# Decoder block on eight cores: dummy matmuls at the start, a product moved from GpSimd to VectorE, constants in one transfer

**Trace summary.** One profiled execution on the slowest core, in us unless ns is written; L12 is line 12 of the kernel. 1 busy time (PEld: TensorE's weight loads), 2 busy tenths in 40 slices (PEclk: granted clock), 3 DMA queues, 4 the chain that ended last, 5 costly groups with the idle time before them and its releaser, 6 DMA issues.

```text
span 788.1 us, 8523 instructions; the slowest of 8 cores (763.5 to 788.1 us)
## 1 busy us (share of the span) xinstructions
PE 618.1 (78%) x3518; PEld 247.9 (31%) x3518; DVE 182.2 (23%) x447; ACT 102.3 (13%) x196; POOL 115.1 (15%) x169
## 2 busy tenths in 40 slices
PE   5997999999999976999786666666666666666664
PEld 2653444444444343443332222222221111111112
DVE  3940278239209428010500000000000000000003
ACT  5611021221223111210300000000000000000001
POOL 4799533003300300000000000000000000000000
PEclk9999998878888887899899999999999999999998
DMA  8998976746987999999999999999999999999993
GB/s 263 342 333 263 316 202 216 228 157 209 283 275 259 301 322 346 338 341 335 343 344 338 333 346 344 341 339 331 342 344 341 328 345 346 345 344 320 348 343 115
DMA packets 47382, 241.30 MB, mean 306 GB/s; under 512 B 13968, under 2 KB 15536, under 8 KB 19696
## 3 DMA queue, kind: packets, MB, share of 16 engines
q1 hardware_dynamic: 43792, 237.52, 90.0%
q10 hardware_dynamic: 3088, 1.92, 1.0%
q0 software_dynamic: 464, 1.33, 0.6%
HBM read 237.86 MB, written 2.88 MB: 305 GB/s over the span
## 4 chain that ended last, share of the span: by engine, by line
DMA 55%; PE 34%; DVE 5%; POOL 4%; issue 1%; ACT 1%; ACTq 0%; SPq 0%; DVEq 0%; POOLq 0%
DMA w_raw<-wstream 50%; PE main L1017 16%; PE main L1010 11%; PE side L1122 2%; DMA u_by_block<-u_scratch 2%; DMA u_scratch<-u_stage 2%; DVE param L717 1%; PE side L1024 1%; DMA param<-params 1%; PE side L1112 1%; PE side L1150 0%; PE side L1160 0%; PE side L1147 0%; POOL pool_tmp L478 0%; PE side L1179 0%
## 5 line engine op out<-in xcount | busy, mean ns | idle before, releaser
L1017 PE MATMUL main<-w_raw,h_own 128*64 128x512 f32 x832 | 213.4, 641 | 61.7 <-DMA w_raw<-wstream 57.4
L1017 PE MATMUL main<-w_raw,relu_squared 128*64 128x512 f32 x512 | 125.6, 611 | 70.9 <-DMA w_raw<-wstream 70.2
L1010 PE MATMUL main<-h,w_raw 128*128 128x512 f32 (+1 forms) x320 | 139.2, 596 | 9.6 <-DMA w_raw<-wstream 9.5
L1017 PEld LDWEIGHTS main<-w_raw,h_own 128*64 128x64 f32 x832 | 59.7, 143 | 179.5 <-issue 154.6
L1010 PEld LDWEIGHTS main<-h,w_raw 128*128 128x128 f32 x320 | 63.2, 206 | 84.8 <-issue 72.9
L496 ACT ACTIVATE product_stage<-main 128x512 f32<-128x512 f32 x46 | 27.4, 597 | 436.7 <-PE main L1017 436.7
L1017 PEld LDWEIGHTS main<-w_raw,relu_squared 128*64 128x64 f32 x512 | 32.9, 137 | 162.0 <-DMA w_raw<-wstream 91.8
L492 POOL TENSOR_TENSOR relu_squared<-relu 128x256 f32<-128x256 f32 x16 | 9.8, 612 | 307.0 <-DVE relu L796 307.0
L850 DVE TENSOR_TENSOR out_by_gain<-side,gain 128x256 f32<-128x256 f32 x8 | 3.4, 420 | 217.1 <-ACT out_squares L585 217.1
L796 DVE SCALAR_TENSOR_TENSOR relu<-side,stats 128x256 f32<-128x256 f32 x16 | 6.8, 425 | 178.2 <-PE side L1024 178.2
L1024 PEld LDWEIGHTS side<-ident_twice,product_stage 128*64 128x64 f32 x736 | 31.1, 143 | 26.5 <-issue 24.1
(11 more groups left out here) (192 smaller groups left out, 433.4 us busy)
## 6 DMA issues: line engine op xcount, KB each, us to landing
w_raw<-wstream SPq DMA_DIRECT2D x216, 1024.0 KB, 32.5
x<-x_t SPq DMA_DIRECT2D x7, 512.0 KB, 15.5
w_raw<-wstream SPq DMA_DIRECT2D x4, 512.0 KB, 20.3
u_scratch<-u_stage SPq DMA_DIRECT2D x4, 512.0 KB, 12.5
u_by_block<-u_scratch SPq DMA_DIRECT2D x4, 512.0 KB, 9.3
c_padded<-c_pad ACTq DMA_DIRECT2D x4, 256.0 KB, 13.3
x<-x_t SPq DMA_DIRECT2D x2, 256.0 KB, 5.9
b_bar<-b_rows POOLq DMA_DIRECT2D x1, 512.0 KB, 9.8
```

What stands on the lines that cost most here:

```text
L1010: ins = mm(banks[m], w[:, c], H[:, k] if tokens is None else by_slot(H[:, k])[:, :, tokens], start=a and not (one_bank and m == 1), stop=z)
L1017: ins = mm(bank[OWN * i:OWN * i + OWN], x[:, k0 + i], w[:, BLK * i:BLK * i + BLK], start=first, stop=last)
```

**Old kernel.**

- time, median of 3 runs: 782.2 us (781.51 to 783.08)
- profiled execution, its own time: 789.92 us
- its span on the slowest core (763.5 to 788.1 us over the cores): 788.1 us
- TensorE matmul busy: 618.1 us (78%)
- VectorE, ScalarE, GpSimd busy: 182.2, 102.3, 115.1 us
- bytes moved by DMA: 241.30 MB
- chain that ended last: DMA 55%, PE 34%, DVE 5%, POOL 4%

**Reference program.**

```python
h = rms_norm(x, g_pre);  z = h @ w_in            # -> q | k | v | u | gate_attn | gate_ssm
o_attn = sliding_window_gqa_sinks(rope(q), rope(k), v, sinks)   # window 128
# S5 mixer: 64 groups x 16 channels, 64 complex states per group
dt = exp(log_dt); a = exp(lam*dt); coef = (a - 1) / lam
bb = coef * b                                     # complex: "B times coefficients"
xs = scan(a, bb @ u);  y = gelu(Re(c @ xs) + d*u)
zg = y @ w_glu;  o_ssm = zg[:, :1024] * sigmoid(zg[:, 1024:])
m = sigmoid(gate_attn) * (o_attn @ w_a) + sigmoid(gate_ssm) * (o_ssm @ w_s)
x = x + rms_norm(m @ w_out, g_post)
x = x + rms_norm(relu(rms_norm(x, g2) @ w_up)**2 @ w_down, g2_post)
```

**Patch.** TensorE first does 12 matmuls of the 128x128 tile of ones with itself, into a bank of `side` that nothing else uses yet. B times coefficients is done by VectorE in a new function `input_rows`, after `coefficients` and before `h_own` is copied; GpSimd waits for `bbar_ready`. Powers 9 to 16 are made by GpSimd after table 1 and no longer before it. The parameters come in one transfer instead of three, and identity, `ident_twice`, columns, mask and permutation in one transfer on SyncE's queue, issued after unit 1 of the weights, instead of five on GpSimd's queue at the start. The scores of the first four heads move from after unit 18 to after unit 20, and the last load of u for the own tokens three units later.

```diff
 PRE = (T - OWN) // L
 HEADS = N_Q // 2
 BLK = 512
+ONCE_AT = [0, P, P + OWN, P + OWN + 32, P + OWN + 32 + KEYS, P + OWN + 32 + KEYS + P]
+ONCE = ONCE_AT[-1]
 
 RING = 12
+WARM = 12
 HALF = 1024
 
 LOG2E = 1.4426950408889634
...
 U_READ_AT = [n + 1 for n in U_END]
 STORE_OFF = [1, 1, 5, 3]
 LOAD_OFF = [1, 8, 6, 6]
-UO_OFF = [2, 10, 7, 7]
+UO_OFF = [2, 10, 7, 10]
 UO_AT = [n + d for n, d in zip(U_END, UO_OFF)]
 TABLE_AT = [4, 6, 13, 15, 26, 27, 39, 43]
 V_AT = [9, 21, 35, 51]
...
 C_AT = [7] + [n + 1 for n in Y_AT[:3]]
 VT_AT = 16
 ROPE_AT = 18
-S_AT = [18, 29]
+S_AT = [20, 29]
 PT_AT = [24, 34]
 PV_AT = [33, 37]
 STAGES = 14
...
     T1 = at("chain_tmp", [PAIR_TILES * 2 * PRE], 136)
     KSH = at("k_shuffled", [KEYS], 136)
     QSH = at("q_shuffled", [HEADS, OWN], 137)
-    A = [at(f"param{k}", [ST], 136 + 0.125 * k) for k in range(12)]
+    A3 = at("params_in", [3 * ST], 136)
+    A = [A3[:, ST * k:ST * k + ST] for k in range(3)] + [at(f"param{k}", [ST], 136 + 0.125 * k) for k in range(3, 12)]
     R1 = at("chunk_sum1", [PAIR_TILES, 2 * CHUNKS], 139.5)
     R2 = at("chunk_sum2", [PAIR_TILES, 2 * CHUNKS], 139.9375)
     F = at("chunk_states", [PAIR_TILES, 2, CHUNKS], 140.375)
...
     OSP = at("o_ssm", [CT, OWN], 199)
     AP = at("relu_squared", [FF // P, OWN], 128)
 
-    IDENT = at("ident", [P], 202)
-    TWICE = at("ident_twice", [OWN], 202.5)
-    ONES = at("ones", [P], 202.75)
-    GAIN = at("gain", [4, KT], 203.25)
-    COLS = at("cols", [32], 203.5)
-    MASK = at("mask", [KEYS], 203.75)
-    VT = at("v_tok", [2, P], 204.5)
-    MX = at("softmax_max", [HEADS], 205.5)
-    NMX = at("softmax_neg_max", [HEADS], 205.5625)
-    SMK = at("softmax_sink", [HEADS], 205.625)
-    SES = at("softmax_exp_sink", [HEADS], 205.6875)
-    RS = at("softmax_sum", [HEADS], 205.75)
-    PERM = at("channel_order", [P], 205.875)
+    CONSTS = at("consts_in", [ONCE], 202)
+    IDENT, TWICE, COLS, MASK, PERM = (CONSTS[:, a:b] for a, b in zip(ONCE_AT, ONCE_AT[1:]))
+    ONES = at("ones", [P], 204.125)
+    GAIN = at("gain", [4, KT], 204.625)
+    VT = at("v_tok", [2, P], 204.875)
+    MX = at("softmax_max", [HEADS], 205.875)
+    NMX = at("softmax_neg_max", [HEADS], 205.9375)
+    SMK = at("softmax_sink", [HEADS], 206)
+    SES = at("softmax_exp_sink", [HEADS], 206.0625)
+    RS = at("softmax_sum", [HEADS], 206.125)
     RO = at("rstd_own", [OWN], 206.375)
     UD = at("u_own_by_d", [2, 2, OWN], 206.625)
     assert 207.625 * 1024 + base <= nc.sbuf_usable_end
...
                 window_tiles(k)
                 if k % 2:
                     unit(k // 2)
+                if k == 3:
+                    sp.dma_start(CONSTS[:], consts[:, 0:ONCE]).then_inc(consts_landed, 16)
             for n in range(4, N_UNIT):
                 unit(n)
                 if n in STORE_AFTER:
...
 
             tt = nc.gpsimd.tensor_tensor
             nc.gpsimd.memset(ONES[:], 1.0).then_inc(ones_set, 1)
-            pool.dma_start(COLS[:], cols).then_inc(cols_landed, 16)
-            pool.dma_start(IDENT[:], consts[:, 0:P]).then_inc(consts_landed, 16)
-            pool.dma_start(TWICE[:], consts[:, P:P + OWN]).then_inc(consts_landed, 16)
-            pool.dma_start(MASK[:], consts[:, P + OWN:P + OWN + KEYS]).then_inc(mask_landed, 16)
-            pool.dma_start(PERM[:], consts[:, P + OWN + 3 * KEYS + 2 * OWN:]).then_inc(consts_landed, 16)
 
 
             for k in range(KT // 2):
...
             powers(((2, 1, 1, 1), (3, 1, 2, 2), (5, 1, 4, 4)))
 
 
-            pool.wait_ge(b_landed, 16)
-            br, bi = BBAR[:, :, 0], BBAR[:, :, 1]
-            cr, ci = (A[k][:].unsqueeze(2).to_broadcast([P, ST, SSM_C]) for k in (2, 10))
-            b1, b2 = (AB[:, 2 * k:2 * k + 2].rearrange("p q r i c -> p (q r i c)").rearrange("p (s c) -> p s c", c=SSM_C)
-                      for k in range(2))
-            tt(b1, bi, ci, ALU.mult)
-            link(tt(b2, br, ci, ALU.mult))
-            tt(br, br, cr, ALU.mult)
-            link(tt(bi, bi, cr, ALU.mult))
-            tt(br, br, b1, ALU.subtract)
-            link(tt(bi, bi, b2, ALU.add))
-
-
+            pool.wait_ge(bbar_ready, 1)
             for c in range(CT):
-                if c == 1:
+                if c == 2:
                     powers(((15, 16, 1, 8), (14, 15, 1, 8), (12, 14, 2, 14), (9, 13, 3, 12)))
                 if c == 2:
                     powers(((22, 9, 1, 8), (21, 22, 1, 22), (19, 21, 2, 21), (17, 19, 2, 21)), signal_powers)
...
                 copy(ZS[:, j % 2], job_bank(j)).then_inc(block_read, 1)
 
             act.dma_start(GAIN[:], gains.rearrange("p (a k) -> p a k", a=4)).then_inc(gain_landed, 16)
-            for k in range(3):
-                act.dma_start(A[k][:], params[k]).then_inc(par_landed, 16)
+            act.dma_start(A3[:], params).then_inc(par_landed, 16)
             act.wait_ge(ones_set, 1)
             nc.scalar.activation(ZS[:, 0, 0:1], ONES[:, 0:1], ACT.Square)
             act.wait_ge(gain_landed, 16)
...
                 nc.vector.tensor_copy(PW[:, 0, 1], A[7][:])
                 nc.vector.tensor_copy(PW[:, 1, 1], A[6][:])
                 tt(A[10][:], A[10][:], A[11][:], ALU.mult).then_inc(coef_ready, 1)
+
+            def input_rows():
+
+                v.wait_ge(b_landed, 16)
+                v.wait_ge(coef_ready, 1)
+                br, bi = BBAR[:, :, 0], BBAR[:, :, 1]
+                cr, ci = (A[k][:].unsqueeze(2).to_broadcast([P, ST, SSM_C]) for k in (2, 10))
+                b1, b2 = (AB[:, 2 * k:2 * k + 2].rearrange("p q r i c -> p (q r i c)").rearrange("p (s c) -> p s c", c=SSM_C)
+                          for k in range(2))
+                tt(b1, bi, ci, ALU.mult)
+                link(tt(b2, br, ci, ALU.mult))
+                tt(br, br, cr, ALU.mult)
+                link(tt(bi, bi, cr, ALU.mult))
+                tt(br, br, b1, ALU.subtract)
+                tt(bi, bi, b2, ALU.add).then_inc(bbar_ready, 1)
+                v.wait_ge(bbar_ready, 1)
 
             def first_work(j):
 
...
             angles()
             decay()
             coefficients()
+            input_rows()
             v.wait_ge(h_ready, KT)
             nc.vector.tensor_copy(HP[:].rearrange("p m (i k) -> p m i k", i=L),
                                   H[:].rearrange("p m (i k) -> p m i k", i=L)[:, :, :, PRE:NB]).then_inc(hp_ready, 1)
...
                         ins = mm(side[d, 2, 0:256].rearrange("p (i t) -> p i t", i=4), VT[0:keys, a, d], PTB[0:keys, a, :, d],
                                  start=a == 0, stop=a == 1)
                 ins.then_inc(pv_done, 1)
+
+            pe.wait_ge(ones_set, 1)
+            for _ in range(WARM):
+                mm(side[:, 0, 0:P], ONES[:], ONES[:], start=True, stop=True)
 
             for n in range(N_UNIT):
                 half(2 * n)
...
```

More of the change, by code:

```diff
@@ L181, in inc, with build @@
         return self.n
-def build(nc, wstream, xT, x_own, gains, params, b_rows, c_pad, consts, cols, out):
+def build(nc, wstream, xT, x_own, gains, params, b_rows, c_pad, consts, out):
     u_dram = nc.dram_tensor("u_scratch", [CT, L, SSM_C, SSM_G // CT, NB], F32, kind="Internal").ap()
@@ L277, in build @@
         x_first_landed, sq_first = sem("x_first_landed"), sem("sq_first")
-        gain_landed, cols_landed, consts_landed, par_landed, b_landed = (
-            sem("gain_landed"), sem("cols_landed"), sem("consts_landed"), sem("par_landed"), sem("b_landed"))
+        gain_landed, consts_landed, par_landed, b_landed = (
+            sem("gain_landed"), sem("consts_landed"), sem("par_landed"), sem("b_landed"))
         ones_set, h_ready, hp_ready, sq_ready, sq_read = (
@@ L283, in build @@
         angle_ready, trig_ready, coef_ready = sem("angle_ready"), sem("trig_ready"), sem("coef_ready")
+        bbar_ready = sem("bbar_ready")
         pool_step, dve_step = sem("pool_step"), sem("dve_step")
@@ L288, in build @@
         uo_stored, uo_landed, ud_ready = sem("uo_stored"), sem("uo_landed"), sem("ud_ready")
-        c_landed, c_ready, rope_landed, mask_landed = sem("c_landed"), sem("c_ready"), sem("rope_landed"), sem("mask_landed")
+        c_landed, c_ready, rope_landed = sem("c_landed"), sem("c_ready"), sem("rope_landed")
         v_done, v_ready, ti_done, xs_ready = sem("v_done"), sem("v_ready"), sem("ti_done"), sem("xs_ready")
@@ L519, in u_own_store @@
                 if p == 0:
-                    act.wait_ge(cols_landed, 16)
+                    act.wait_ge(consts_landed, 16)
                 for c in range(2):
@@ L643, in _ @@
                 if n == C_AT[0]:
-                    act.dma_start(ROPE[:], consts[:, P + OWN + KEYS:P + OWN + 3 * KEYS + 2 * OWN].rearrange("p (a t) -> p a t", a=2)
+                    act.dma_start(ROPE[:], consts[:, ONCE:].rearrange("p (a t) -> p a t", a=2)
                                   ).then_inc(rope_landed, 16)
@@ L722, in inverse_square @@
             def inverse_square():
-                v.wait_ge(par_landed, 48)
+                v.wait_ge(par_landed, 16)
```

(17 more changed lines are left out.)

**Forecast.** TensorE sets the pace in the first 80 us, the saturated weight stream from about 250 us. Terms -5.0 - 1.5 - 1.0 + 0.7 = -6.8 us gave 775.4 us, range 771.5 to 780.0.

**Outcome.** Faster: a run takes 1.1% less time than it did.

The changed kernel took 774.3 us (median of 14 runs, 771.36 to 792.64) beside 784.7 us of the kernel before in the same comparison. The ratio is 0.9885, with a 95% interval of 0.9859 to 0.9912, so it is faster by about 9 us; this ratio and the 9 us leave out the executions more than 1.5% above the fastest of their kernel, six of the 14 before and one of the 14 after, which the medians include.

The account below looks back on a forecast made before the run.

Parts of the forecast that it names:

- the half clock behind that pause: Behind TensorE's 3.4 us pause near 72 us: the stretch at granted clock 0.62 goes, -1.5 us.
- the start: TensorE's 9.5 us wait for its first weights: fewer small-row transfers and warm matmuls estimated at -1.0 us.
- 0.7 us lost again: Allowance in the sum, at no named place: a little of the gain lost again to the clock, +0.7 us.
- the stream carries early time to the end: From about 250 us: saturated weight stream, 341 GB/s, carries each microsecond TensorE gains early, through earlier buffer release, to the end.
- both waits for tables go: TensorE's waits of 1.6 and 3.4 us for the first two tables, made by GpSimd, both vanish: -5.0 us.
- these 6.5 us: First two tables: -5.0 us of TensorE waits and -1.5 us of slow clock behind the pause, all reaching the end.
- later scores cost nothing on the path: Scores of the first four heads: moving them later costs nothing on the path; no term in the sum.
- the clock might fall to 0.81 sooner, for 783.5 us: Without the 72 us pause, clock 0.81 from near 76 us costs about 8 us; slower overall given 0.05.

**Why the prediction was right in its size and wrong in some of its parts.**

The forecast was 775.4 us, 6.8 us less than 782.2: 6.5 us for the two tables that TensorE no longer waits for and the half clock behind that pause, 1.0 us for the start, 0.7 us lost again, and nothing for the scores. The kernel took 774.3 us, with a ratio of 0.9885 (0.9859 to 0.9912).

**Main cause.** On one chip, cores at full clock went from 766.6 to 758.2 us, 8.4 us less, and two parts of the change together made it: the first two tables come before TensorE needs them, and the scores stand two units later. With the tables alone (B times coefficients on VectorE, powers 9 to 16 later) a core took 765.6 us against 766.3; with the scores alone 761.9; with everything of the change but the scores moved, 766.3, that is nothing; with everything but the tables, 763.4. These four ran on another chip, where the kernel before took 766.3 us and the changed kernel was not run. By 260 us the changed kernel had moved 76.7 MB and the kernel before 73.1, and the weight stream at 340 GB/s turns those 3.6 MB into an estimated 10.6 us; the spans of these two traces differ by 11.7 us.

**That the stream carries early time to the end: right, where the stream runs at the same rate.** In the traces of the kernel before, of the changed kernel on the chip of the 758.2 us, and of either part alone, 338 to 341 GB/s are moved from 300 to 700 us, and the spans are ordered as the megabytes moved by 260 us are. The trace of the changed kernel from the comparison that gave the 774.3 us is an exception: it had 75.2 MB by 260 us, 2.1 MB more than undisturbed cores of the kernel before, but moved only 335 to 337 GB/s afterwards, and its cores took 769.9 us on average against 769.6. Why is open.

**That both waits for tables go: right.** 5.0 us of waiting (3.4 and 1.6) became none. Six products took 4.1 us on VectorE against 6.8 us on GpSimd, and the first table was ready before TensorE came. The half clock behind the 3.4 us pause (0.62 between 76 and 80 us) went as well. The Trainium skill says in "TensorE: Matmul & The Clock Gate", Part 1, that an engine left idle falls to half its clock and gets it back only after it has been busy again. The trace agrees: the clock is 1.00 there on core 2 of the changed kernel, now that the pause is gone.

**That these 6.5 us all reach the end: wrong by themselves.** This is the term that fails. With the tables alone TensorE was 6.4 us ahead at the first block of u and only 1.2 us ahead at the second. It ran into the scores, the products of q and k, which need the q that VectorE rotates. VectorE does the rotation in the midst of its chain for the first block of u, and that rotation ended at 134.7 us before and at 133.2 us with the tables alone, only 1.5 us earlier. The chain starts when `c_padded`, a table for the output of the state space part, has landed, at 94.9 us before and 96.0 us with the tables alone; ScalarE asks for it at 78 to 80 us in both, since it has first waited, 13 to 17 us, for u to be stored; and that store shares its queue with the weights and took 19.3 us to land. VectorE waits for nothing of GpSimd in that chain, but 9 to 10 of its 37 to 40 us come from products that last 1.1 us in place of 0.3 while GpSimd multiplies, before and after. The wait at the scores grew from 3.9 to 7.8 us and the clock from 130 to 140 us fell from 0.77 to 0.64 on average. That this wait is what held the tables back is shown by moving the scores: beside later scores the early tables paid 5.2 us, 763.4 us without them, 758.2 us with them (on two chips on which the kernel before differs by 0.3 us). What sets the time of the rotation is read from the traces; neither the store nor GpSimd's share was tried.

**That later scores cost nothing on the path: right, and the wrong question.** They cost nothing, but they were worth 4.4 us alone and about 8 us beside the other parts (with the scores put back after unit 18 a core took 766.3 us, against 758.2). The forecast had counted no gain for them. It was read from core 1, where the list of waits up to 300 us shows no wait at the scores. Core 1 ran that stretch at a clock of 0.81, and was late enough to find the rotation done; cores 2 to 7 of the same execution waited 3.4 to 5.9 us there. So the size came out right by luck: a part that was left out stood in for two that were overrated.

**The start: overrated.** The forecast gave 1.0 us to fewer small transfers and warm matmuls. Putting the eight transfers back gave 758.4 against 758.2 us. Taking the dummies away gave 756.1 us, 2.1 us less than with them; at the first table they were worth 0.3 us. What they cost stands near 210 us: in the traces with dummies TensorE pauses there for about 1 us and the clock falls behind the pause on some cores, 16.0 us for a stretch that takes 13.8 us without them.

**That the clock might fall to 0.81 sooner, for 783.5 us.** The fear was that without the pause at 72 us this stretch would begin near 76 us in place of 110. It belonged to cores 0 and 1; cores 4 and 5 had 0.96 from 110 to 150 us. The stretch does not need the early tables to begin early: on cores 6 and 7 it lasted from 20 to about 180 us in a trace of the changed kernel and in one of the kernel before with only the scores moved alike. Such stretches come to a pair of cores in executions of both kernels, and a core that has one took 787.8 us before and 785.2 us after. In the execution of the kernel before whose profile was read, the two slowest cores were of this kind (786.9 and 788.1 us, against 763.5 to 774.2 us of the others), and in 13 of the 14 of the changed kernel in the first comparison there was no core above 780 us. So the measured 9 us and the 8.4 us of undisturbed cores agree in size, but they are not shown to be the same gain. In the first comparison the cores of the changed kernel above 0.955 took 767.1 us, 9 us more than on the second chip, and of the timed executions of the kernel before in that comparison the clocks are not on record; a part of the 9 us can come from how often such a pair occurs, or from the chip, and that stays open.

**Given back, and exchanged.** One new wait came with the early tables: 1.5 us on average for the first block of u, whose load waits for the same store; with the tables late again it is gone. The 4.8 us for the fourth block of u are an exchange. They stand in all six traces with the last load of u for the own tokens three units later (4.7 to 5.8 us on average), the ones without dummies and with eight transfers included, and in none of the three without that move (0.2 us at most on average over undisturbed cores). Those three have 4.5 to 5.0 us a little earlier, at `product_stage`, and the six have none there: ScalarE stood still until u was stored, so as to ask for that load, before it made the tile that TensorE needed. Core 2 of the kernel with only the scores moved, then core 0 of the changed kernel:

```profile
245.77 0.71 PE L1024 MATMUL side<-ident_twice,product_stage 128*64 128x64 f32 x16 [3.69 <-ACT product_stage L496]
```

```profile
250.53 3.69 PE L1125 MATMUL side<-u_by_block,block_weights 128*64 128x64 f32 x64 [3.65 <-DMA u_by_block<-u_scratch]
```

The move was not run alone. From the third block of u to the fourth it was 50.4 us with only the scores moved, and 49.1 us in the changed kernel without its dummies, so it can be worth about 1 us.

**What to carry to other kernels.**

When a wait is removed in a kernel in which several engines work in fixed orders, follow the engine to its next meeting with each of the others, and ask whether that other engine gets earlier by as much. Here one had not: it hung on a store in the queue of the weights, and most of the 6 us became a longer wait until that meeting was moved too. Read the waits on more than the slowest core: a core that is slowed by its clock hides the waits that the others have. And test parts singly as well as together, since here -0.7 and -4.4 us made -8.4 us with the rest, and one part of the rest, the dummy matmuls, cost 2.1 us.

**What the hardware showed beyond that.**

- A granted clock of 0.81 over 100 to 200 us came to pairs of cores (0 and 1, or 6 and 7, in the traces), while other pairs ran at 1.00. It cost a core about 20 us (787.8 against 766.6 us) when it lay before 260 us, where TensorE sets the pace, and little where it lay behind 260 us: in the trace with the tables alone, cores 2 and 3 had a mean clock of 0.94 and still took 766.6 and 767.7 us.
- GpSimd's products on 128x32 took 0.25 us each in the kernel before. While VectorE made B times coefficients beside them they took 0.65 to 0.75 us; two of them on core 2 of the changed kernel:

```profile
38.49 0.75 POOL L438 TENSOR_TENSOR pool_tmp<-powers 128x32 f32<-128x32 f32 x1
39.20 0.69 POOL L439 TENSOR_TENSOR pool_tmp<-powers 128x32 f32<-128x32 f32 x1
```

  VectorE's took 0.69 to 0.74 us, so each of GpSimd's lasted about as long as one of VectorE's. In the same way VectorE's products on 128x128 took 1.1 us in place of 0.3 while GpSimd made products of 1.1 to 1.3 us. The Trainium skill says in "SBUF — State Buffer", "Who interferes with whom", that the two engines share a port pair under an exclusive lock, and that a VectorE instruction with two inputs in SBUF contends with a GpSimd instruction that reads SBUF. These durations agree.
- The 12 dummy matmuls made the changed kernel 2.1 us longer on cores at full clock (758.2 +- 0.2 against 756.1 +- 0.2 us), though they end before the first weights are there: 200 us later TensorE pauses for 0.4 to 1.2 us, and on four of six cores its clock falls to half behind the pause, while without them neither is seen on any core.
